# Hybrid decoder step with routed experts: w1 kept in two alternating places and fetched a step ahead in one transfer

## What was changed

The memory of `next_w[0]` and `next_w[1]` (together 32 KB per partition of `reg`) becomes a second place for w1. Even steps read w1 from `wbuf[0]`, odd steps from there. From step 2 on, one transfer of 4 MB brings w1 (`gate`), issued when TensorE has finished w1 of two steps before, and it is issued ahead of w3 and w2 of the step before its own. w3 and w2 keep their halves, their places and their waits. SyncE's and TensorE's loops take two steps in each pass, so that the place of w1 is fixed in the code. In the output projection, the product that forms the second sum of the LayerNorm comes one group of rows later (`n == 8` for `n == 7`).

```diff
--- before.py
+++ after.py
@@ -357,27 +357,36 @@
                 sp.dma_start(next_w[i], weights(b, 1, c, size)).then_inc(next_in[i], 16)
             sp.wait_ge(steps_ready, 1)
             n = step_count(sp)
+
+            def gate(s, odd):
+
+                e = sp.value_load(steps_i[0:1, bass.ds(s, 1)], min_val=0, max_val=NE - 1)
+                sp.wait_ge(h1_ps, s - 1)
+                dst, landed = (reg[:, 0:4 * CK * GC], next_in[0]) if odd else (wbuf[0][:, :], w_in_sem[0][0])
+                sp.dma_start(dst, weights(0, e, 0, NCH)).then_inc(landed, 16)
+
+            def others(s):
+                e = sp.value_load(steps_i[0:1, bass.ds(s, 1)], min_val=0, max_val=NE - 1)
+                for b in (1, 2):
+                    expert(b, e, freed(b, s))
+
             with sp.If(2 < n):
-                e = sp.value_load(steps_i[0:1, 2:3], min_val=0, max_val=NE - 1)
-                sp.wait_ge(w_free[0][1], 1)
-                sp.dma_start(view(wbuf[0], 0, 2 * CK * GC), weights(0, e, 0, 2)).then_inc(w_in_sem[0][0], 16)
-                sp.wait_ge(h1_ps, 1)
-                sp.dma_start(view(wbuf[0], 2 * CK * GC, 2 * CK * GC), weights(0, e, 2, 2)).then_inc(w_in_sem[0][2], 16)
+                gate(2, False)
             freed(1, 1)(1)
             sp.dma_start(view(wbuf[1], CK * GC, CK * GC), weights(1, 1, 1, 1)).then_inc(w_in_sem[1][0], 16)
             freed(1, 1)(3)
             sp.dma_start(view(wbuf[1], 2 * CK * GC, 2 * CK * GC), weights(1, 1, 2, 2)).then_inc(w_in_sem[1][2], 16)
             expert(2, 1, freed(2, 1))
+            with sp.If(3 < n):
+                gate(3, True)
             with sp.If(2 < n):
-                e = sp.value_load(steps_i[0:1, 2:3], min_val=0, max_val=NE - 1)
-                for b in (1, 2):
-                    expert(b, e, freed(b, 2))
-            with sp.Fori(3, NSTEP) as s:
-                with sp.If(s < n):
-                    e = sp.value_load(steps_i[0:1, bass.ds(s, 1)], min_val=0, max_val=NE - 1)
-                    expert(0, e, lambda c: sp.wait_ge(w_free[0][c], s - 1) if c < NCH - 1 else sp.wait_ge(h1_ps, s))
-                    for b in (1, 2):
-                        expert(b, e, freed(b, s))
+                others(2)
+            with sp.Fori(1, NSTEP // 2) as i:
+                for s, odd in ((2 * i + 1, True), (2 * i + 2, False)):
+                    with sp.If(s < n):
+                        with sp.If(s + 1 < n):
+                            gate(s + 1, not odd)
+                        others(s)
 
             sp.wait_ge(last_sb, 1)
             for q in range(4):
@@ -891,7 +900,7 @@
                 if n == 5:
                     pe.wait_ge(ln_red, 1)
                     pe.matmul(bk(6, T), ones, lsum, start=True, stop=True).then_inc(ln_ps, 1)
-                if n == 7:
+                if n == 8:
                     pe.wait_ge(ln_red, 2)
                     pe.matmul(bk(6, T), ones, lsum, start=True, stop=True).then_inc(ln_ps, 1)
             pe.wait_ge(ln_rt, 1)
@@ -1033,7 +1042,7 @@
                                         start=(i == 0 and c == 0), stop=(i == 2 and c == 1))
                 ins.then_inc(rows_ps, 1)
 
-            def head(s, passes=()):
+            def head(s, passes=(), pair=0, odd=False):
 
                 pe.wait_ge(xw_ready, 2 * s + 2)
                 for b in range(2):
@@ -1042,18 +1051,17 @@
                     pe.wait_ge(hg_ready, s + 1)
                     for c in range(NCH):
                         first = isinstance(s, int) and s == 1
-                        own = first and (b, c) in ((0, 0), (0, 1), (0, 2), (0, 3), (1, 0))
+                        own = odd and b == 0 or first and (b, c) == (1, 0)
+                        w = view(wbuf[b], 0, KT, GC)
                         if own:
                             i = c // 2 if b == 0 else 2
-                            if c % 2 == 0:
-                                pe.wait_ge(next_in[i], 16)
+                            if c == 0 or first and c == 2:
+                                pe.wait_ge(next_in[i], 16 * (pair + 1))
                             w = next_w[i].rearrange("p (k n) -> p k n", n=GC)
                         elif first and (b, c) == (1, 1):
                             pe.wait_ge(w_in_sem[1][0], base + 16)
-                        elif c % 2 == 0:
-                            pe.wait_ge(w_in_sem[b][c], base + 16 * s if b or isinstance(s, int) else base - 16 + 16 * s)
-                        if not own:
-                            w = view(wbuf[b], 0, KT, GC)
+                        elif c == 0 or c == 2 and (b or isinstance(s, int)):
+                            pe.wait_ge(w_in_sem[b][c], base + 16 * (s if b else pair))
                         for k in range(CK * c, CK * c + CK):
                             for half_ in range(2):
                                 ins = pe.matmul(bank[b][BLK * half_:BLK * half_ + BLK, 0:256], xw[:, 2 * (k % 8) + k // 8, :],
@@ -1061,7 +1069,7 @@
                                                 start=(k == 0), stop=(k == KT - 1))
                         if c == NCH - 1:
                             ins.then_inc(done, 1)
-                        elif not own:
+                        else:
                             ins.then_inc(w_free[b][c], 1)
                         if NCH * b + c < len(passes):
                             add_up(s, passes[NCH * b + c])
@@ -1105,23 +1113,24 @@
             turn_hidden(1)
             expert_out(1)
             turn_tokens(1)
-            head(1, range(4))
+            head(1, range(4), 0, True)
             n = step_count(pe)
-            with pe.Fori(2, NSTEP + 1) as s:
-                with pe.If(s < n + 1):
-                    with pe.If(s < n):
-                        turn_tokens(s)
-                    turn_hidden(s)
-                    add_up(s - 1, 4)
-                    expert_out(s)
-                    with pe.If(n < s + 1):
-                        add_up(s, 0)
-                        add_up(s, 1)
-                        add_up(s, 5)
-                        add_up(s, 2)
-                        add_up(s, 3)
-                    with pe.If(s < n):
-                        head(s, range(4))
+            with pe.Fori(1, NSTEP // 2 + 1) as pair:
+                for s, odd in ((2 * pair, False), (2 * pair + 1, True)):
+                    with pe.If(s < n + 1):
+                        with pe.If(s < n):
+                            turn_tokens(s)
+                        turn_hidden(s)
+                        add_up(s - 1, 4)
+                        expert_out(s)
+                        with pe.If(n < s + 1):
+                            add_up(s, 0)
+                            add_up(s, 1)
+                            add_up(s, 5)
+                            add_up(s, 2)
+                            add_up(s, 3)
+                        with pe.If(s < n):
+                            head(s, range(4), pair, odd)
 
 
         @block.vector
```

## What the kernel has to compute

```python
n = rms_norm(x);  a, g, q, k, v = split(n @ w_in)
c = silu(layer_norm(causal_depthwise_conv(a * sigmoid(g))))
o = window_attention(q, k, v)
x = x + concat(c, o) @ w_out
h2 = rms_norm(x)
# top 1 of 4 groups, then top 2 of its 8 experts; the tokens of an expert in blocks
def run_block(rows, e):
    xb = h2[rows]
    hdn = silu(xb @ w1[e]) * (xb @ w3[e])
    return hdn @ w2[e]
y = x + segment_sum(gate * run_block(rows, e))
```

## Where the time went without the edit

| | us |
|---|---|
| median of 3 runs | 1379.52 (1379.5 to 1379.72) |
| the profiled execution | 1375.34 |
| its span | 1373.4 |
| TensorE busy | 1299.5 (95%) |
| VectorE busy | 516.0 (38%) |
| chain that ended last: transfers of expert weights | 42% |
| the same chain: TensorE | 41% |

### Its profile

How to read it: one execution, slowest core, us unless ns; L and a number is a source line. 1 busy time by engine, 2 the same in 40 slices (tenths; PEclk the granted TensorE clock), 3 DMA queues, 4 the chain that set the end, 5 groups by cost and what they waited for, 6 DMA issues and landing times.

```text
span 1373.4 us, 20310 instructions
## 1 busy us (share of the span) xinstructions
PE 1299.5 (95%) x7861; PEld 696.7 (51%) x7861; DVE 516.0 (38%) x1157; ACT 147.7 (11%) x300; POOL 131.7 (10%) x225
## 2 busy tenths in 40 slices
PE   6999999998999999999999999999989999998996
PEld 4777787843445554445444444444444444444442
DVE  2223799999215322233222222322222322222232
ACT  1012343102222000000000000000000000000000
POOL 0000009970000000000000000000000000000000
PEclk9999999999999999999999999999999999999998
DMA  9952132083337989999999999999999999999993
GB/s 346 320 186 109 60 139 108 30 300 123 123 123 305 399 355 427 424 426 424 426 427 425 426 427 425 424 426 426 425 427 424 424 426 426 425 427 425 424 424 125
DMA packets 68397, 458.68 MB, mean 334 GB/s; under 512 B 11867, under 2 KB 14405, under 8 KB 35582
## 3 DMA queue, kind: packets, MB, share of 16 engines
q1 hardware_dynamic: 55941, 440.55, 77.5%
q10 hardware_dynamic: 8105, 13.08, 2.8%
q0 software_dynamic: 4320, 4.65, 1.0%
HBM read 464.03 MB, written 8.18 MB: 344 GB/s over the span
## 4 chain that ended last, share of the span: by engine, by line
DMA 42%; PE 41%; DVE 14%; issue 1%; ACT 1%; SPq 0%; ACTq 0%; DVEq 0%
DMA wbuf<-in_w 42%; PE bank L1059 15%; DVE reg L1249 9%; PE bank L726 6%; PE bank L859 5%; PE bank L1017 4%; PE bank L1089 4%; PE bank L699 3%; PE bank L672 2%; DVE reg L1144 1%; DMA x_sb<-in_x_prompt 1%; PE bank L1022 1%; PE bank L864 1%; DVE reg L1251 0%; DVE x_sb L1147 0%
## 5 line engine op out<-in xcount | busy, mean ns | idle before, releaser
L1059 PE MATMUL bank<-wbuf,reg 128*64 128x256 f32 x3888 | 455.1, 385 | 40.6 <-DMA wbuf<-in_w 39.7
L1059 PEld LDWEIGHTS bank<-wbuf,reg 128*64 128x64 f32 x3888 | 269.5, 137 | 272.0 <-issue 93.7
L1147 DVE TENSOR_TENSOR x_sb<-x_sb,bank 128x512 f32<-128x512 f32 (+1 forms) x280 | 180.7, 684 | 317.3 <-PE bank L1017 255.6
L1089 PE MATMUL bank<-wbuf,reg 128*64 128x512 f32 x992 | 223.5, 597 | 0.6 <-ACT reg L642 0.5
L726 PE MATMUL bank<-reg,wbuf 128*128 128x288 f32 x768 | 190.1, 406 | 0.0
L726 PEld LDWEIGHTS bank<-reg,wbuf 128*128 128x128 f32 x768 | 144.4, 190 | 38.2
L1089 PEld LDWEIGHTS bank<-wbuf,reg 128*64 128x64 f32 x992 | 66.5, 136 | 155.7 <-issue 136.5
L1017 PE MATMUL bank<-reg 64*128 64x512 f32 x496 | 139.5, 640 | 1.1 <-DVE reg L1531 1.1
L1249 DVE SCALAR_TENSOR_TENSOR reg<-reg,small 128x256 f32<-128x256 f32 x348 | 122.7, 429 | 0.0
L859 PE MATMUL bank<-wbuf,reg 128*128 128x512 f32 x256 | 112.7, 595 | 0.0
L1531 DVE TENSOR_SCALAR reg<-bank,reg 128x512 f32<-128x512 f32 x31 | 23.3, 751 | 210.3 <-PE bank L1089 210.3
(11 more groups left out here) (214 smaller groups left out, 561.6 us busy)
## 6 DMA issues: line engine op xcount, KB each, us to landing
wbuf<-in_w SPq DMA_DIRECT2D x183, 2048.0 KB, 24.5
wbuf<-in_w_in SPq DMA_DIRECT2D x28, 1024.0 KB, 11.9
wbuf<-in_w_out SPq DMA_DIRECT2D x16, 1024.0 KB, 9.9
x_sb<-in_x_prompt ACTq DMA_DIRECT2D x4, 1024.0 KB, 6.3
reg<-in_w SPq DMA_DIRECT2D x2, 2048.0 KB, 22.6
x_rows<-reg ACTq DMA_DIRECT2D x2, 1024.0 KB, 16.1
out<-x_sb SPq DMA_DIRECT2D x4, 512.0 KB, 4.2
reg<-in_cache_k ACTq DMA_DIRECT2D x1, 1024.0 KB, 14.6
```

Of the source, the lines that this page charges most:

```text
L1059: ins = pe.matmul(bank[b][BLK * half_:BLK * half_ + BLK, 0:256], xw[:, 2 * (k % 8) + k // 8, :], w[:, k % (2 * CK) if own else k, 256 * ha ...
L1089: ins = pe.matmul(bank[2 + part_][BLK * half_:BLK * half_ + BLK, :], hT[:, c % 2, c // 2, :], w[:, c, 1024 * half_ + 512 * part_:1024 * ha ...
L1147: return dve.tensor_tensor(out, a, b, ALU.add)
```

## Timing with the edit

The kernel needs nearly the same time, 0.27% less.

| | before | with the change |
|---|---|---|
| median, us | 1378.64 (9 runs, 1374.46 to 1379.98) | 1375.14 (9 runs, 1372.89 to 1375.82) |
| the profiled execution, us | 1375.34 | 1375.82 |
| its span, us | 1373.4 | 1373.9 |

The ratio is 0.9973 (95% interval 0.9962 to 0.9983): the kernel became faster by 0.27%. Yet the two profiled executions differ by 0.5 us the other way.

What follows compares the result with a forecast made beforehand. The prediction took weight transfers to bound the expert stage from step 2 on: +10.07 - 4.7 - 1.6 - 1.24 = +2.5 us, +2.9 with longer loop code, giving 1382.4 us, range 1375.5 to 1387.5.

Steps and rivals of the forecast that it cites:

- the wait was priced by its length: Output projection: TensorE's 3.22 us wait for the second LayerNorm sum goes, ScalarE's rows come some 4 us later; 1.6 us gained.
- steps can't become shorter: Expert stage from step 2: transfer engines at a share of 1.0, so steps of the same bytes stay at 30.21 us.
- The rival named in the prediction: Expert-stage w1: one 4 MB transfer with longer rows saves 0.3 us a step, 8.4 us, giving 1374 us; faster: 0.23.
- TensorE waiting for w1 in every step from step 2 on: Expert stage: TensorE waits for the first half of w1 in every step, so weight transfers bind the stage.
- the tail: End of expert stage: the last w2 but one lands 10.07 us later, less the gains; 1.24 us of waiting behind it absorbed.
- the hole: Weight stream, 480 to 490 us: share 0.48, 5.2 us idle; issuing w1 of step 3 early closes 4.7 us.
- longer code: Loop code twice as long: some extra cost, raising the sum from +2.5 to +2.9 us.

## Looking back

### Why the prediction was wrong: the gain lay in the moved LayerNorm product, and the clock went with it

The prediction was 1382.4 us, slower by 0.21% of the 1379.52 us known then; measured were 1375.14 us, faster by 0.27% (ratio 0.9973, 0.9962 to 0.9983).

**The main cause.** The gain is that of one line, which moves the product that forms the second LayerNorm sum behind the next group of rows. With that line alone the kernel took 1372.78 us, ratio 0.9969 (0.9956 to 0.9983), 4.3 us less by the ratio and 5.9 us less by the medians. With the whole change but without that line it took 1378.23 us, ratio 0.9995 (0.9982 to 1.0008). So the transfers, which are most of the diff, make no difference that was measured, and the line makes all of it. The traces agree. From where step 1 begins on its w1 to the end took 903.8 us in both traces of the kernel before and 903.9 us with the line alone; with the new transfers it took 904.6 us, and 904.7 us without the line. So the transfers cost some 0.8 us there, and what is gained is gained ahead of step 1.

**The step that failed first: the wait was priced by its length.** The prediction took 1.6 us for it: 3.22 us of TensorE waiting for VectorE, less what ScalarE then takes later. That was nearly right for one trace: from the rows ahead of the wait to the next rows of the same kind it was 21.29 us in the trace that the prediction was made from, and it is 19.5 us in all five traces with the product moved, 1.8 us less. What it lacked is the clock behind the wait. In a second trace of the unchanged kernel, and in that of the change without the line, the granted clock is 0.83 over the 10 us from 330 us on, and the stretch takes 22.71 and 22.96 us; in the first trace the clock was 1.00. With the product moved TensorE is busy for all of these 10 us, and the clock is 1.00 in all five traces. So the line is worth 1.8 us in an execution whose clock holds and 3.2 to 3.5 us in one whose clock falls. Of 28 executions of the kernel before, 9 took 1374.1 to 1374.9 us with a mean clock of 0.995 or 0.996, and most of the others 1378 to 1380 us with 0.990 to 0.994; with the product moved alone 9 of 11 took 1371.8 to 1373.8 us. The mean clock does not sort the executions by itself: two of these 9 had 0.993. The Trainium skill, "TensorE: Matmul & The Clock Gate", Part 1, says that the clock is gated by how busy the engine has lately been; the traces agree in that the low clock at 330 us stands behind the wait and is gone with it, and they show besides that the same wait of 3.2 us is followed by it in two executions and not in a third.

The sign of it stood in the table of before: the profiled execution took 1375.34 us where the timed ones took 1379.5 to 1379.72. A trace that is 4 us quicker than the runs lacks something that the runs have, and rows from it price that something at nothing.

Part of the gain stays unsettled: 1.8 to 3.5 us are seen in the traces, and 4.3 or 5.9 us were measured. The second trace of before also has more of the lower clock between 430 and 450 us (0.78 and 0.88 for 1.00 and 0.83), which costs 1.6 us there. That this piece follows from the first is not shown: the trace of the changed kernel has 0.66 from 430 to 440 us without a wait at 330, and the trace of the change without the line has the wait, and then the same 1.00 and 0.83 as the quick one.

**The second step that failed: steps can't become shorter.** This is the larger miss in the sum, 4.2 us. The prediction held the steps at 30.21 us, as the transfer engines were already at a share of 1.0. They became 30.02 us, 4.2 us over the 22 steps from 635 to 1296 us; three traces with the new transfers have 30.01 or 30.02 us, three without them 30.20 or 30.21. The rival named in the prediction was of this kind, by longer rows, and its 1374 us came near by luck. It asked 0.3 us a step of the rows, and with w1 in halves of 16 KB rows again, fetched at the same early point, the steps took 30.06 us and the kernel 1375.12 us. So longer rows are worth about 0.04 us a step; 0.15 us come with the rest of the new transfers. Why these shorten a step at the same bytes stays open: in the packets of the trace a row of 16 KB took 615 ns on average before and 613 ns with w1 ahead in halves.

**A reading that was wrong without harm.** The prediction has TensorE waiting for w1 in every step from step 2 on. In its trace TensorE has no gap from 500 to 600 us, and the first such wait in the chain ends at 665.22:

```profile
500.00:600.00 100.00, 100.00 (x710) 49.03 (x706) 29.25 (x47) 5.11 (x10) 3.60 (x6) 1.00 1.01 426
```

The sum is not touched by it, as the stream runs at a share of 1.01 there and sets when the later steps begin.

**What held: the tail.** The prediction charged 10.07 us for w1 of the last step going ahead of w3 and w2 of the step before it, and gave back 1.24 us, as TensorE has only its own work from there on. The trace shows 47.7 us from that w2 to the end (47.9 foretold, 49.2 before), and the w2 in use at 1326.18 us where it was in use at 1324.23, 1.95 us later; 10.07 us less 4.7 for the earlier stream and 4.2 for the shorter steps would be 1.2. This is read from two traces; no run changed this order alone.

**What held: the hole.** 4.7 us were foretold for the transfer that fills the stretch from 480 to 490 us. With this one transfer put behind the others again the share there was 0.66 and the kernel took 3.5 us more by the medians, 5.4 us by the ratios; from step 1 to the end its trace has 909.1 us for 904.6, 4.5 us more.

With these, the transfers add up to +10.07 - 1.24 - 4.7 - 4.2, about nothing, and some 0.8 us more from step 1 to the end is what the traces show. The prediction had +4.1 there, for want of the last term. The 0.4 us that it added for longer code was not measured by itself.

### What to carry to other kernels

Where TensorE sets the pace, a short wait can be worth more than its length: look whether the granted clock falls behind it, and whether it does so in every execution. Where the profiled execution is quicker or slower than the timed ones, find what separates them before a sum is made from its rows. Where one change touches two stages, take the time of each stage from the traces by itself; here that parted the transfers from the moved product to within 0.2 us, where whole executions spread over 5 us and more. And fetching the next weights earlier in a stream that is already full moves the last weights back by as much as it moves these forward; what it gains for certain is the holes that it fills. The 0.19 us that each step gained here besides has no cause shown.

### What the runs showed of the hardware that was not expected

A transfer into 64 partitions ran at about half the rate. With w1 in two transfers of 64 partitions each, a row of 32 KB took 2522 ns on its transfer engine, against 1216 ns in a transfer into all 128, and the stream fell from 425 to 251 GB/s with the engines' share at 0.97: they were busy, but slow. (This and the other times of rows are means over 700 to 1300 us.) The rows of the other weights, which still went into all 128 partitions, slowed with them: one of 16 KB took 930 ns for 615. The Trainium skill, "SBUF — State Buffer", on the port swizzle of its Door 1, says that the bandwidth depends on how many of the 16 ports the partitions reach, and by its table either half of the partitions reaches 8; the doubled time of a row of w1 agrees.

The granted clock fell not only behind a wait. In the trace of the changed kernel it is 0.66 from 430 to 440 us, with TensorE busy for 9.65 of these 10 us and for 9.38 of the 10 us ahead of them.

In the packets of these traces a transfer engine takes 314 ns for 8 KB, 615 ns for 16 KB and 1216 ns for 32 KB, so a doubled row saves 13 or 14 ns. And the 16 engines drift apart: before, the first and the last of them to finish a piece of w2 were 1.7 us apart at 504 us and 15 us apart at 1349 us, and TensorE waits for the last.
